# The second mixer's triangular solve on four 64x64 tiles of TensorE

**Trace summary.** The page is one execution under the profiler, slowest core; times in us unless marked ns, Lnnn a source line. Parts: engine busy times, 40 slices in busy tenths (PEclk is TensorE's granted clock), DMA queues, the critical chain, the costliest instruction groups (busy, mean ns, idle before and its releaser), DMA issues.

```text
span 1680.1 us, 29978 instructions
## 1 busy us (share of the span) xinstructions
PE 1566.5 (93%) x12396; PEld 988.4 (59%) x12396; DVE 704.3 (42%) x1085; ACT 384.3 (23%) x591; POOL 119.8 (7%) x101
## 2 busy tenths in 40 slices
PE   5889869999999999996999999597999999999996
PEld 5887836454454444544999999576445445444452
DVE  2695545222232232225878545726322223222224
ACT  3342200111111111112676322420111111111111
POOL 1004400000000000002000260320000000000000
PEclk9998978999999999997999999898999999999998
DMA  9310055999999999995442002218799999999992
GB/s 328 126 51 2 11 231 195 387 411 414 411 416 415 410 416 409 417 413 181 163 147 93 2 4 113 98 65 336 296 409 411 416 412 413 413 414 415 412 413 122
DMA packets 102642, 470.89 MB, mean 280 GB/s; under 512 B 10080, under 2 KB 11248, under 8 KB 69280
## 3 DMA queue, kind: packets, MB, share of 16 engines
q1 hardware_dynamic: 100480, 463.21, 69.1%
q0 software_dynamic: 2080, 6.45, 1.2%
HBM read 468.58 MB, written 1.05 MB: 280 GB/s over the span
## 4 chain that ended last, share of the span: by engine, by line
PE 87%; DVE 8%; ACT 3%; issue 1%; DMA 1%; POOL 0%; SPq 0%; DVEq 0%; ACTq 0%
PE ps L1995 27%; PE ps L2015 14%; PE ps L334 10%; PE ps L1966 8%; PE ps L2039 7%; PE ps L510 5%; PE ps L1426 3%; PE ps L708 2%; PE ps L2109 2%; PE ps L2007 2%; PE ps L685 1%; DMA wide_ring<-in_l_w_in 1%; PE ps L1978 1%; PE ps L2101 1%; ACT w_parts L310 1%
## 5 line engine op out<-in xcount | busy, mean ns | idle before, releaser
L1995 PE MATMUL ps<-wide_ring,arena 128*64 128x512 f32 x2048 | 453.6, 595 | 0.0
L1995 PEld LDWEIGHTS ps<-wide_ring,arena 128*64 128x64 f32 x2048 | 141.4, 137 | 265.1 <-issue 261.2
L2015 PE MATMUL ps<-narrow_ring,arena 128*64 128x512 f32 x1024 | 239.3, 598 | 0.0
L334 PE MATMUL ps<-xT_high,w_parts 128*128 128x256 f32 x1120 | 211.3, 289 | 15.3 <-ACT w_parts L310 10.3
L334 PEld LDWEIGHTS ps<-xT_high,w_parts 128*128 128x128 f32 x1120 | 178.5, 194 | 18.1 <-issue 11.7
L2308 DVE TENSOR_TENSOR y_parts<-ps,y_parts 128x512 fp32r<-128x512 f32 x128 | 88.1, 688 | 196.6 <-ACT y_parts L2183 196.6
L2179 ACT ACTIVATE arena<-ps 128x256 f32<-128x256 f32 x64 | 24.6, 385 | 563.5 <-PE ps L1995 563.5
L1966 PEld LDWEIGHTS ps<-one_hots,h_parts 128*128 128x128 f32 x1024 | 132.0, 189 | 34.0 <-issue 24.3
L2039 PE MATMUL ps<-y_parts,one_hots_turned 128*128 128x512 f32 x512 | 146.1, 407 | 0.8 <-DVE y_parts L2308 0.8
L2015 PEld LDWEIGHTS ps<-narrow_ring,arena 128*64 128x64 f32 x1024 | 67.8, 136 | 132.9 <-issue 132.1
L1966 PE MATMUL ps<-one_hots,h_parts 128*128 128x256 f32 x1024 | 140.1, 285 | 2.9 <-DVE one_hots L2276 2.9
(11 more groups left out here) (349 smaller groups left out, 1623.5 us busy)
## 6 DMA issues: line engine op xcount, KB each, us to landing
wide_ring<-in_l_exp_gate SPq DMA_DIRECT2D x128, 1024.0 KB, 9.5
wide_ring<-in_l_exp_up SPq DMA_DIRECT2D x256, 512.0 KB, 11.1
narrow_ring<-in_l_exp_down SPq DMA_DIRECT2D x128, 1024.0 KB, 16.2
wide_ring<-in_l_w_in SPq DMA_DIRECT2D x37, 512.0 KB, 5.2
wide_ring<-in_l_w_in SPq DMA_DIRECT2D x18, 1024.0 KB, 8.5
wide_ring<-in_l_w_out SPq DMA_DIRECT2D x12, 512.0 KB, 4.9
wide_ring<-in_l_w_out SPq DMA_DIRECT2D x6, 1024.0 KB, 7.6
ln_gain<-in_l_ln_g POOLq DMA_DIRECT2D x4, 512.0 KB, 6.0
```

The lines of the kernel that those rows point to most:

```text
L334: last = nc.tensor.matmul(ps[:, u % 4, half * 256:(half + 1) * 256], lhsT, rhs, start=(n == 0), stop=(n == 3 * KT - 1))
L1995: last = mm(ps[64 * e:64 * e + 64, 4 + p, :], hTe[:, p, kt, 64 * e:64 * e + 64], gu_view((wide0 + 2 * p + e) % RING, kt), start=(kt == 0), ...
L2015: last = mm(ps[64 * e:64 * e + 64, 6 + h, :], turned[:, p, j * P + 64 * e:j * P + 64 * e + 64], narrow[:, slot, j * D + h * 512:j * D + h ...
```

**Timings so far.**

| what | value |
| --- | --- |
| time, three runs | 1681.05, 1682.3, 1684.42 us, median 1682.3 |
| profiled execution: its own time, its span | 1681.86 us, 1680.1 us |
| PE busy over the span | 1566.5 us (93%) |
| level 0 of the solve on TensorE | from 961.83 us, 3.88 us |
| levels 1 to 5 on TensorE | from 969.35 us, 52.58 us |
| in 969.3 to 1021.9 us: PE, DVE, ACT, POOL busy | 52.60, 24.05, 12.30, 23.63 us |
| granted clock of TensorE there | 1.00 |
| one VectorE subtraction, ScalarE copy (128x512) | 687 ns, 586 ns |
| one GpSimd mask (128x512) | 1342 ns mean |
| one level on TensorE (ScalarE's first copies of levels 2 and 3: 981.68, 992.88 us) | 11.20 us |

**Computes.**

```python
lower = jnp.where(strict, jnp.einsum('bnhid,bnhjd->bnhij', kb, k) * decay, 0.0)
rhs = jnp.concatenate([v * beta[..., None], kb * jnp.exp(g)[..., None]], axis=-1)
sol = lax.linalg.triangular_solve(jnp.eye(C_CHUNK, dtype=F32) + lower, rhs, left_side=True, lower=True, unit_diagonal=True)
u, w = sol[..., :dv], sol[..., dv:]
```

**Change tried.** In the second mixer's solve, the products T1 and XQX of two chunks are issued interleaved, from `quads`. The even chunk keeps its place. For the odd chunk X and Q of an even head lie in the other half of the partitions, so that its products read one half of the rows and write the other: the four products of a step go to four different 64x64 tiles. XQXT stays on two tiles. To turn the odd chunks' matrices, two fp32 products of 128x512 with a permutation matrix (`C_SWAP`) are issued between levels 0 and 1, and VectorE copies them out. Levels 1 to 4 are a loop on TensorE with semaphore values computed from the counter; level 5 stands behind it. XQXT now uses banks 0 to 3, so `solved` starts with banks 4 to 7. GpSimd scales the keys after its masks instead of between them. Some semaphores of the routing share one name. The first mixer's solve keeps its form. The core of the diff:

```diff
+        def quads(s, pair, halves, banks, left, right, sem):
+            for u in range(8):
+                for b, home in zip(pair, halves):
+                    for par in range(2):
+                        rows, out = half(par ^ home[0]), half(par ^ home[1])
+                        last = nc.tensor.matmul(ps[out, banks[b], u * CS:(u + 1) * CS], left[rows, 8 * b + u, :], right[rows, 8 * b + u, :],
+                                                start=True, stop=True)
+                    if u == 7:
+                        last.then_inc(S[sem], 1)
+        def products(s, bank, b, left, right, turned=0):
 
             n = units(s)
             for u in range(n):
                 for par in range(2):
-                    last = nc.tensor.matmul(ps[half(par), bank, u * CS:(u + 1) * CS], left[half(par), n * b + u, :],
+                    last = nc.tensor.matmul(ps[half(par ^ turned), bank, u * CS:(u + 1) * CS], left[half(par), n * b + u, :],
                                             cst[half(par), C_IDC:C_IDC + CS] if right is None else right[half(par), n * b + u, :],
                                             start=True, stop=True)
             return last
...
@@ -522,16 +536,18 @@
                     if lv == 0:
 
                         pool.wait_ge(S["AT_ready"], b + 1 if s < SOLVE1 else AT0 + 2 * b + 1)
+                    elif lv == 1 and b % 2 and s >= SOLVE1:
+                        pool.wait_ge(S["AT_ready"], AT0 + 8 + b // 2 + 1)
                     elif lv >= 2:
-                        pool.wait_ge(S["T1_done"], 24 * s + 4 * (lv - 2) + b + 1)
-                        if lv == 2:
+                        pool.wait_ge(S["T1_done"], 24 * s + 4 * (lv - (2 if s < SOLVE1 else 1)) + b + 1)
+                        if lv == 2 and s < SOLVE1:
                             pool.wait_ge(S["XT_ready"], 24 * s + b + 1)
                     nc.gpsimd.tensor_tensor(batch(s, Q, b), batch(s, AT, b), level_mask(s, lv), ALU.mult).then_inc(S["QT_ready"], 1)
                 if beside:
                     beside(lv)
 
         def QT_of(s, lv):
-            return ((Q0a, Q0b) if s < SOLVE1 else (Q1a, Q1b))[lv % 2]
+            return (Q0a, Q0b)[lv % 2] if s < SOLVE1 else (Q1b if lv else Q1a)
 
         def X_of(s):
...
+        def solve_pe_quads(pe, s, beside):
+            X, XT, T1 = X_of(s)
+            for b in range(4):
+                pe.wait_ge(S["QT_ready"], 24 * s + b + 1)
+                products(s, b, b, QT_of(s, 0), None, b % 2).then_inc(S["T1_done"], 1)
+            pe.wait_ge(S["k_out"], 4)
+            for i, b in enumerate((1, 3)):
+                mm = nc.tensor.matmul(ps[:, 6 + i, :], cm(C_SWAP), AT1[:, 8 * b:8 * b + 8, :].rearrange("p n i -> p (n i)"), start=True, stop=True)
+                mm.then_inc(S["halves_swapped"], 1)
+            beside()
+            FLIPPED, STRAIGHT = (1, 0), (0, 0)
+            pairs = ((0, 1), (2, 3))
+            def begin(last):
+                if not last:
+                    pe.sem_inc(S["half_level_begun"], 1)
+            def level(lv, last):
+                for pair in pairs:
+                    pe.wait_ge(S["QT_ready"], lv * 4 + (24 * s + pair[1] + 1))
+                    pe.wait_ge(S["X_ready"], lv * 4 + (20 * s - 4 + pair[1] + 1))
+                    pe.wait_ge(S["XT_ready"], lv * 4 + (24 * s - 4 + pair[1] + 1))
+                    begin(last)
+                    quads(s, pair, (STRAIGHT, FLIPPED), range(4), QT_of(s, 1), X, "T1_done")
+                for pair in pairs:
+                    pe.wait_ge(S["T1_ready"], lv * 4 + (20 * s - 4 + pair[1] + 1))
+                    pe.wait_ge(S["XT_ready"], lv * 4 + (24 * s - 4 + pair[1] + 1))
+                    pe.wait_ge(S["k_out"], 8)
+                    begin(last)
+                    if not last:
+                        quads(s, pair, (STRAIGHT, (0, 1)), range(4, 8), XT, T1, "XQX_done")
+                    for b in pair:
+                        products(s, b, b, T1, XT).then_inc(S["XQXT_done"], 1)
+            with pe.Fori(1, LEVELS - 1) as lv:
+                level(lv, False)
+            level(LEVELS - 1, True)
...
+        def solve_dve_quads(dve, v, s):
+            X, XT, T1 = X_of(s)
+            for b in range(4):
+                dve.wait_ge(S["QT_ready"], 24 * s + b + 1)
+                v.scalar_tensor_tensor(out=batch(s, XT, b), in0=batch(s, QT_of(s, 0), b), scalar=-1.0,
+                                       in1=unit_matrix(s), op0=ALU.mult, op1=ALU.add).then_inc(S["XT_ready"], 1)
+                dve.wait_ge(S["T1_done"], 24 * s + b + 1)
+                v.scalar_tensor_tensor(out=batch(s, X, b), in0=solve_bank(s, b), scalar=-1.0,
+                                       in1=unit_matrix(s), op0=ALU.mult, op1=ALU.add).then_inc(S["X_ready"], 1)
+                if b == 1:
+                    dve.wait_ge(S["QT_ready"], 24 * s + 4)
+                    for i, n in enumerate((1, 3)):
+                        dve.wait_ge(S["halves_swapped"], i + 1)
+                        v.tensor_copy(batch(s, AT1, n), solve_bank(s, 6 + i)).then_inc(S["AT_ready"], 1)
+            for lv in range(1, LEVELS):
+                for pair in ((0, 1), (2, 3)):
+                    if lv < LEVELS - 1:
+                        for b in pair:
+                            dve.wait_ge(S["XQX_done"], 16 * s + 4 * (lv - 1) + b + 1)
+                            dve.wait_ge(S["X_ready"], 20 * s + 4 * (lv - 1) + b + 1)
+                            v.tensor_tensor(batch(s, X, b), batch(s, X, b), solve_bank(s, 4 + b), ALU.subtract).then_inc(S["X_ready"], 1)
+                    for b in pair:
+                        dve.wait_ge(S["XQXT_done"], 20 * s + 4 * (lv - 1) + b + 1)
+                        dve.wait_ge(S["XT_ready"], 24 * s + 4 * (lv - 1) + b + 1)
+                        v.tensor_tensor(batch(s, XT, b), batch(s, XT, b), solve_bank(s, b), ALU.subtract).then_inc(S["XT_ready"], 1)
...
             def turned_keys(c):
 
-                if c > 2:
-                    return
                 pool.wait_ge(S["gdn_step"], GSTEP["kdb_ready"])
                 pool.wait_ge(S["k_out"], 2 * c + 2)
                 TTg(kdec[:, c], k_c[:, c], spread(kdb[:, c, :], 2, [P, KH, P]), ALU.mult).then_inc(S["kdec_ready"], 1)
 
-            solve_pool(pool, SOLVE1, AT1, turned_keys)
+            solve_pool(pool, SOLVE1, AT1)
+            for c in range(NC - 1):
+                turned_keys(c)
...
                         pe.wait_ge(S["k_out"], q - 3)
+                        if q >= 6:
+                            pe.wait_ge(S["AT_ready"], AT0 + 8 + q - 5)
...
-                pe.wait_ge(S["XT_ready"], 24 * s + 20 + (c + 1 if c % 2 == 0 else 4))
+                pe.wait_ge(S["XT_ready"], 24 * s + 20 + (1, 4, 4, 4)[c])
                 if c >= 2:
                     pe.wait_ge(S["u_out"], c - 1)
                     pe.wait_ge(S["w_out"], c - 1)
-                b0 = 4 * (c % 2)
+                b0 = 4 - 4 * (c % 2)
...
-            solve_pe(pe, SOLVE1, lambda: turn_keys(2))
+            solve_pe_quads(pe, SOLVE1, lambda: turn_keys(2))
```

More of the change, by code:

```diff
@@ L46 @@
 O_ITERS = (ROUNDS - 1) * ITERS
+LOGITS, SHARED_UP, RANKS, ROUTING = 1, 2, 3, 3
 PCOLS = ROUNDS * NE + EPI
@@ L63 @@
 C_INCC = C_STRC + 64
-C_END = C_INCC + 64
+C_SWAP = C_INCC + 64
+C_END = C_SWAP + 128
 SLOPES = [2.0 ** (-8.0 * (i + 1) / 4) for i in range(4)]
@@ L94, in constants @@
     c[:, C_INCC:C_INCC + 64] = j <= i
+    c[:, C_SWAP:C_SWAP + P] = (p ^ 64) == f
     dist = P + p[:, :, None] - np.arange(2 * P)[None, None, :]
@@ L503, in unit_matrix @@
             return spread(cm(C_IDC, CS), 1, [P, units(s), CS])
-        def products(s, bank, b, left, right):
+        def quads(s, pair, halves, banks, left, right, sem):
[8 more added lines that the diff above has]
+        def products(s, bank, b, left, right, turned=0):
             n = units(s)
@@ L1547, in m1_act @@
                 act.wait_ge(S["w1_done"], c + 1)
-                nc.scalar.copy(wT[:, c], ps[:, 4 * (c % 2) + 2:4 * (c % 2) + 4, :].rearrange("p t (n i) -> p t n i", n=KH)).then_inc(S["w_out"], 1)
+                nc.scalar.copy(wT[:, c], ps[:, 6 - 4 * (c % 2):8 - 4 * (c % 2), :].rearrange("p t (n i) -> p t n i", n=KH)).then_inc(S["w_out"], 1)
             for q in range(2):
@@ L1686, in m1_dve @@
                 tt_(aT_[:, chunk(c), :], Ed[:, chunk(c), :], pair[:, :, 0, :], ALU.mult).then_inc(S["AT_ready"], 1)
-            solve_dve(dve, v, SOLVE1)
+            solve_dve_quads(dve, v, SOLVE1)
             def gated_rows(c):
@@ L1696, in values_out @@
                 dve.wait_ge(S["u1_done"], c + 1)
-                v.tensor_copy(v_c[:, c], ps[:, 4 * (c % 2):4 * (c % 2) + 2, :].rearrange("p b (n d) -> p (b n) d", n=4)).then_inc(S["u_out"], 1)
+                v.tensor_copy(v_c[:, c], ps[:, 4 - 4 * (c % 2):6 - 4 * (c % 2), :].rearrange("p b (n d) -> p (b n) d", n=4)).then_inc(S["u_out"], 1)
             def bank(n):
@@ L2102, in _ @@
                                   start=(kt == 0), stop=(kt == KT - 1))
```

(12 more changed lines are left out.)

**After the run.** New time over old: 0.9938, so faster.

| | before | after |
| --- | --- | --- |
| time, median of 5 runs | 1682.3 us (1680.57 to 1684.42) | 1669.6 us (1668.65 to 1673.77) |
| profiled execution: time, span | 1681.86, 1680.1 us | 1668.65, 1666.5 us |
| level 0 on TensorE | 3.88 us | 3.36 us |
| swaps | none | 1.92 us |
| levels 1 to 5, from the first product to `solved` | 52.58 us | 41.69 us |

The ratio of after to before is 0.9938 (95% interval 0.9923 to 0.9954): faster by 0.62%, about 10.4 us. The two medians lie 12.7 us apart, a ratio of 0.9925, which is within that interval.

What follows compares the result with a forecast made beforehand. The prediction took TensorE's time per product, held at 29.3 ns a record by weight loads in series, to bound the second mixer's solve. It summed 1682.3 + 1.7 (swaps) + 0.5 (loop) = 1684.5 us, range 1669 to 1687.5.

Steps and rivals of the forecast that it cites:

- weight loads in series: In the solve's T1 and XQX, loads take about 30 ns per 64 columns, whichever tile; four tiles stay at 29.3 ns.
- The loop: Levels 1 to 4 on TensorE: the loop's branches add an estimated 0 to 1 us in all.
- The swaps: Ahead of level 1 on TensorE: four fp32 records of 128x512 at 429 ns add 1.7 us to the path.
- the other engines fit: In the solve's levels at the old rate, ScalarE copies, VectorE's 5.5 us and GpSimd's masks bring no new wait.
- The other side: Solve: loads in four quadrants overlap; 16.9 us less 2.2 us, about 2 us of waits, ends at 1669.6 us; faster 0.27.

**Why the prediction was wrong.**

It forecast 1684.5 us, practically no change, for a kernel that then took 1669.6 us, ratio 0.9938, and lay 15 us off.

**The main cause of the outcome.** The solve's levels 1 to 5 took 41.69 us in place of 52.58, since matrix products that go in turn to four different 64x64 tiles overlap: each tile takes a record every 58.3 ns, before and after, and four of them side by side gave 15 to 18 ns a record in place of 29.3. That needs instructions to arrive as fast, and so the loop on the engine. With the interleaving alone undone, the ratio to the kernel before was 0.9974 and the levels took 47.97 us; with the loop alone undone it was 1.0007 and 53.44 us; with the loop alone put into the kernel before, 0.9996 and 53.24 us. Either part without the other brings 0.26% or nothing.

**The step that failed: weight loads in series.** The prediction took two rates in the kernel before for a floor under any arrangement of tiles: the gate products, 30.0 ns a record with 16 columns on 64 columns of weights, and the w products, 60.3 ns with 64 columns on 128 columns of weights. From "double the weights, double the floor" it concluded that weights are loaded one tile after another, about 30 ns for 64 columns "whichever tile they go to", and so "the rate stays at 29.3 ns". Double the weights did mean double the floor, but the floor is that of each tile by itself. Both stretches alternate between two tiles that work side by side, and the trace before already showed it: gate records start in pairs, 7 to 8 ns apart, every 58.3 ns, w records in pairs every 111.7 ns. With the order changed so that one tile's records follow one another, a record still took 58.3 and 111.7 ns at full clock. The mean of 30.0 ns was thus half of a tile's time, and four tiles make it a quarter: the new products took 15 to 18 ns. With the w products of the kernel before split over four quadrants, the same weights took 64 records x 15 ns = 0.96 us in place of 1.93 us, and the kernel took 0.9974 of its time. The Trainium skill, "TensorEngine Tiling (Array Packing)", section "Key Properties", says that different tiles can load weights and multiply in parallel; the 15 ns a record on four tiles, with 58.3 ns on each, agree.

**The loop was sized on the wrong side.** It was an item of cost, "0 to 1 us in all". It is worth 53.44 - 41.69 = 11.75 us under the new products. The trace before showed no wait for it: products there came at 29.3 ns a record, just within the 29 to 31 ns at which instructions arrive when TensorE takes them for the first time. The signs of it were that the solve was one long piece of code whose instructions were used once each, and that a 16 KiB packet of instructions was fetched every 3.5 to 4.3 us all through it.

**What held.** The swaps were put at 1.7 us and took 1.92 us on the path. That level 0 would shorten by 0.52 us was not foreseen; it took 3.36 us in every kernel in which the odd chunks write the other half of the array, and 3.88 us in every one in which they don't. That the other engines fit held even at the shorter level: in 8.2 us VectorE is busy for 5.1 us, and TensorE waits for 0.13 to 0.19 us.

**The other side.** The way to a faster kernel that the prediction named, loads in four quadrants that overlap, is the one that happened, and the 1669.6 us written there equals the measured median; the agreement in the digits is chance. It counted 16.9 us of saved products less 2.2 us for the swaps and the loop and 2 us of waits for ScalarE's copies. The levels gave 10.9 us: the new products run at up to 18 ns and not 14.7 ns, which is 0.6 us a level, the first pass of the loop loses 2.07 us for instructions, and level 5, outside the loop, stands still for 0.4 us. With 1.4 us more ahead of level 1, `solved` begins 9.84 us sooner. The ratio's 10.4 us agree with that within its interval.

**Left open.** What within a tile takes the 58.3 ns. It was the same with 16 and with 64 columns of values, and it went to 111.7 ns with twice the columns of weights, so it goes with the weights. The Trainium skill, "TensorE: Matmul & The Clock Gate", section "Part 3: Packing small matmuls — row/col tiling", says that weight loads overlap with matmuls in flight only where the row group differs. The two column tiles of the gate products share all their rows, and each still took a record every 58.3 ns with the other in work; so either the loads of the two overlap here with the other's matmuls, or something else in a tile sets the 58.3 ns. No run separates the two. That the standstills of TensorE are the supply of instructions rests on three things: they come where instructions are new and go where they repeat; with three more levels written out, the instruction queue moved 10 packets more; and TensorE started again 1.34 to 1.46 us after each fetch had ended, nine times in a row. What fills these 1.4 us no view shows. Nor is it shown why, written out, the four-tile order took 53.44 us and the order of one chunk after the other 51.23 us.

**What to carry to other kernels.**

A mean time per record is no floor of the engine where two tiles take turns: it is one tile's time divided by the tiles at work. Look at the starts of single records. If they come in pairs, each tile has its own pace, and more tiles in turn may give more, as they did here.

Small products on TensorE have two limits close together here: the tiles in work and the supply of instructions. Four 64x64 tiles in turn nearly halve the first, from 29.3 to 15 to 18 ns a record. In a long stretch of straight code the second holds the rate at about 30 ns a record, and a loop on the engine lifts it, at the price of the first pass. Short stretches after slow work are free of it, which is why splitting products into four quadrants paid there without any loop (1677.07 us, 0.9974).

**What the runs showed of the hardware.**

A tile with 64 columns of fp32 weights took a matmul record every 58.3 ns at full clock: with 16 columns of values alone and beside another tile, with 64 columns beside one or three others; a tile with 128 columns of weights took one every 111.7 ns. So products of 64x64 came at 29.3 ns a record on two tiles, 25 to 26 ns when the pair of tiles changed with each 16 products, and 15 to 18 ns on four tiles in turn.

Instructions taken for the first time sustained 29 to 31 ns a record of matmul (each with its weight load), after a burst of 192 records at 18 ns that followed slower work. They came in packets of 16 KiB; TensorE at the fast rate took 128 matmul records and their loads, then stood still until 1.34 to 1.46 us after the next packet had come, every 3.6 to 4.0 us. A loop on the engine, whose body had 384 such matmul records, fetched nothing from its second pass on (no DMA packet in 26 us), and TensorE stood still for at most 0.1 to 0.2 us a pass.

The granted clock fell from 1.00 to 0.50 while the gate products ran on one tile in a row, with TensorE busy throughout; with the tiles alternating it was 1.00 throughout. A record on one tile then took 106.7 ns in place of 58.3, so the granted clock of a stretch has to be read before its time is taken for a rate.
